# Gate products as whole half chunks behind every second step's scores, in place of two triples in two places of every step

## The edit

The change replaces the even spread of the 512 products over 260 places by a spread in whole half chunks. The first place of steps 0, 2, 4, ..., 126 gets 8 products (24 passes); the second place of those steps, and both places of the odd steps, get none. The evacuation, weight-split and weight-load steps follow from the same `bounds`. The two constants only move up in the file.

```diff
+GATE_SLOTS = 130
+SLOTS = 16 * ST
...
-GATE_SLOTS = 130
-SLOTS = 16 * ST
...
-        bounds = [PRODUCTS * i // (2 * GATE_SLOTS) for i in range(2 * GATE_SLOTS + 1)]
+        bounds = [min(KD * ((i + 3) // 4), PRODUCTS) for i in range(2 * GATE_SLOTS + 1)]
```

## The computation

```python
h = rms_norm(x, attn_norm[l])
proj = jnp.einsum('bsd,dc->bsc', h, w_in[l])          # gates: the last 4 * 1024 columns
...
y_fox = fox_attention(fq, fk, fv, ff + fox_f_bias[l])                 # 4 heads, causal
hm = mlstm_chunkwise(mq, mk, mv, mi + mlstm_i_bias[l], mf + mlstm_f_bias[l])   # 4 heads
y_swa = swa_attention(sq, sk, sv, swa_sinks[l], swa_bias)             # 8 heads, window of 128
g = jax.nn.sigmoid(gates.reshape(B, S, N_BRANCH, D_MODEL))
merged = (g[:, :, 0] * jnp.einsum('bsw,wd->bsd', y_fox, w_fox_out[l]) + ...)
```

## The kernel as it stood

| | before |
|---|---|
| median of 3 runs | 3925.29 us (3920.62 to 3925.54) |
| profiled execution: its own time | 3924.85 us |
| profiled execution: its span | 3923.1 us |
| granted TensorE clock, mean of the span | 0.911 |
| TensorE matmul (PE) busy, share of the span | 84% |
| VectorE (DVE) busy / ScalarE (ACT) busy | 34% / 32% |
| matmul passes of the gate products (tile `ga_gate`) | 1536, first at 2263.3 us, last at 2892.9 us |

### Profiler output for the unedited kernel

The page is one execution under the profiler, slowest core; times in us unless marked ns, Lnnn a source line. Parts: engine busy times, 40 slices in busy tenths (PEclk is TensorE's granted clock), DMA queues, the critical chain, the costliest instruction groups (busy, mean ns, idle before and its releaser), DMA issues. The chain is left out here.

```text
span 3923.1 us, 41114 instructions
## 1 busy us (share of the span) xinstructions
PE 3292.7 (84%) x15328; PEld 2596.6 (66%) x15328; DVE 1338.4 (34%) x1927; ACT 1261.8 (32%) x1910; POOL 564.0 (14%) x519
## 2 busy tenths in 40 slices
PE   3886799877755999936697599999997969999999
PEld 2762688765644667725576377777776758888787
DVE  3114777631533665543101222232246120000243
ACT  3112577631223666624311133333342120000111
POOL 1100000000123222221120000000000223333232
PEclk8998899988966999977898799999998979999999
DMA  2312322211033777742131022223244021111212
GB/s 82 112 29 68 79 74 50 70 49 43 22 124 112 291 280 277 274 150 78 62 96 59 12 84 76 65 77 101 81 164 158 25 86 53 43 53 43 81 49 75
DMA packets 248857, 373.33 MB, mean 95 GB/s; under 512 B 43929, under 2 KB 179262, under 8 KB 236418
## 3 DMA queue, kind: packets, MB, share of 16 engines
q1 hardware_dynamic: 214578, 290.38, 23.5%
q10 hardware_dynamic: 18064, 64.10, 4.3%
q0 software_dynamic: 16064, 16.83, 1.5%
HBM read 350.51 MB, written 84.14 MB: 111 GB/s over the span
## 5 line engine op out<-in xcount | busy, mean ns | idle before, releaser
L196 PE MATMUL up_acc<-ffn_h_high,up_ws_high 128*128 128x512 f32 x704 | 275.0, 391 | 13.8 <-DVE up_ws_low L2571 13.8
L198 PE MATMUL up_acc<-ffn_h_high,up_ws_low 128*128 128x512 f32 x704 | 274.8, 390 | 0.0
L197 PE MATMUL up_acc<-ffn_h_low,up_ws_high 128*128 128x512 f32 x704 | 274.8, 390 | 0.0
L2153 DVE TENSOR_TENSOR moe_wgu_low<-moe_raw,moe_wgu_high 128x2048 fp32r<-128x2048 f32 x94 | 211.2, 2288 | 182.7 <-ACT moe_wgu_high L2110 182.7
L196 PE MATMUL ga_gate<-attn_h_high,ga_ws_high 128*128 128x512 f32 x512 | 233.3, 456 | 0.0
L197 PE MATMUL ga_gate<-attn_h_low,ga_ws_high 128*128 128x512 f32 x512 | 205.3, 401 | 0.0
L198 PE MATMUL ga_gate<-attn_h_high,ga_ws_low 128*128 128x512 f32 x512 | 205.1, 401 | 0.0
L2110 ACT ACTIVATE moe_wgu_high<-moe_raw 128x2048 fp32r<-128x2048 f32 x94 | 174.4, 1906 | 42.9 <-PEq L1797 42.9
L2575 DVE TENSOR_TENSOR hidden<-X,up_acc 128x1024 f32 x22 | 26.9, 1221 | 454.9 <-ACT X L2564 454.9
L2078 PE MATMUL moe_down<-moe_raw_down,moe_ht 128*128 128x512 f32 x376 | 169.2, 593 | 1.7 <-ACT moe_ht L2143 1.7
L196 PEld LDWEIGHTS up_acc<-ffn_h_high,up_ws_high 128*128 128x128 f32 x704 | 132.8, 189 | 41.9 <-DVE up_ws_low L2571 14.2
(11 more groups left out here) (600 smaller groups left out, 7409.8 us busy)
## 6 DMA issues: line engine op xcount, KB each, us to landing
moe_raw<-in_w_expert_gate_dram SPq DMA_DIRECT2D x32, 1024.0 KB, 8.7
moe_raw<-in_w_expert_up_dram SPq DMA_DIRECT2D x32, 1024.0 KB, 10.7
moe_raw_down<-in_w_expert_down_dram SPq DMA_DIRECT2D x32, 1024.0 KB, 7.4
scratch_expert_rows<-moe_y ACTq DMA_DIRECT2D x47, 512.0 KB, 8.4
ga_w<-in_w_in_dram SPq DMA_DIRECT2D x32, 512.0 KB, 4.1
scratch_gates<-ga_stage SPq DMA_DIRECT2D x64, 256.0 KB, 3.2
X<-scratch_gates SPq DMA_DIRECT2D x32, 512.0 KB, 3.9
X<-in_w_gate_dram SPq DMA_DIRECT2D x22, 512.0 KB
```

Source lines behind the costliest of these rows:

```text
L196: nc.tensor.matmul(out, w[0], x[0], start=start, stop=False)
L197: nc.tensor.matmul(out, w[0], x[1], start=False, stop=False)
L198: return nc.tensor.matmul(out, w[1], x[0], start=False, stop=stop)
L2153: nc.vector.tensor_tensor(wgu[i % 2][1][:, :, m, :], raw[(2 * i + m) % RAW][:].rearrange("p (c n) -> p c n", n=FF), wgu[i % 2][0][:, :, m, ...
```

## On the chip

New time over old: 1.0452, so slower.

The changed kernel takes 4101.15 us (median of 4 runs, 4097.48 to 4102.93) against 3923.24 us: the ratio is 1.0452, with a 95% interval of 1.0434 to 1.0471. It is slower by 178 us, three times the loss that was forecast, and outside the range.

The account below looks back on a forecast made before the run. TensorE was taken to bound the stage; 70 us of exposed copies less 16 us of saved entries made +54 us, with 6 us counted for the clock, giving 3985 us against 3923.24, range 3948 to 4030.

Parts of the forecast that it names:

- TensorE bounds the stage: In the changed stage TensorE is busy 620 of 631 us, so whatever it gains or loses reaches the end.
- The copies are exposed: Between transposes and value products nothing covers the copy: 45 us lost in 64 window steps, 25 us in 32 fox steps.
- Fewer entries into gate work are a saving: Entries cost about 0.10 us; fox and window pairs go from four to one, saving 14 us, mLSTM pairs 2 us.
- The clock: In the stage, a granted clock nearer 0.93 than 0.97 would add up to 25 us; 6 us of it counted.
- The mLSTM steps cancel: In mLSTM pairs, the wait for VectorE to take the odd step's scores and the saved entry cancel.
- The strongest way to the other side: Gate work entries cost far more than 0.10 us, copies hide behind draining passes: about 3890 us; faster was given 0.07.

## Looking back

### Why the prediction was wrong

The direction was right and the size was not: a loss of 62 us was forecast, with at most 107 us in the range, and 178 us came. The main cause of the measured outcome, in the fox and window steps, is in two parts of about equal size: TensorE waits in the open for ScalarE's copies of the transposed probabilities (87 us), and these waits, together with the attention work of two steps in a row, let TensorE's clock fall to half for parts of the stage (about 73 us). A third part, 26 us, is in the mLSTM steps.

The sum can be walked by measured stretches, from the kernel before to the changed one. In fox and window steps together:

| step | fox + window us | difference |
|---|---|---|
| kernel before | 445.1 | |
| 12 gate passes behind the transposes of every step (copies covered) | 442.0 | -3.1 |
| the same 12 passes behind the scores of every step (copies exposed) | 529.4 | +87.4 |
| 24 passes behind every second step's scores, waits filled with useless passes (clock 0.98 and 0.99) | 525.6 | -3.8 |
| the changed kernel (clock 0.83 to 0.88) | 599.1 | +73.5 |
| mLSTM steps, kernel before to changed kernel: 187.2 to 212.9 | | +25.7 |

The differences add up to 179.7 us, which is what the stage lost (632.3 to 812.0 us). The two small ones say little: they hold 6 and 12 gate passes fewer (1.4 and 2.8 us), which fall in the mLSTM stretch instead.

1. **TensorE bounds the stage, so all that it gains or loses there counts.** Right: the rest of the kernel kept its times (behind the stage 1028 us before and 1026 us after).

2. **The copies are exposed.** The mechanism was right, the size too small: 70 us forecast, 87 us measured. In window steps 0.7 us a step was forecast and 0.79 us measured (275.5 to 325.8 us over 64 steps). In fox steps about 0.78 us was forecast and 1.16 us measured (166.5 to 203.6 us over 32 steps). For these the forecast counted the copy and one hop. It left out that the copy starts only when the last transpose has drained (ended), while a pass that does not need the result can start earlier: with eight transposes from 2346.20 us on, the kernel before issued its next gate pass at 2346.99 us, and its copy started at 2347.28 us, 0.29 us later.

```profile
2346.99 0.48 PE L196 MATMUL ga_gate<-attn_h_high,ga_ws_high 128*128 128x512 f32 x1
```

The other 0.1 us a step is not explained; the lower clock of the fox steps with the copies exposed (0.96 against 0.99) may be in it.

3. **Fewer entries into gate work are a saving.** The sign held and the size did not: 16 us was forecast, from 0.10 us an entry. With half the entries and the copies covered, the fox and window steps took 3 us less, at most about 0.03 us an entry, and the whole kernel 7 us less. Two single window steps show where the rest went. From scores to scores a step took 4.22 us before (2708.21 to 2712.43) and 4.17 us with 12 passes behind the transposes (2868.37 to 2872.54). The slow first pass behind the scores (0.33 us to the next) is gone, but the transposes now stand behind the scores and hold the next instruction 0.19 us (2869.00 to 2869.19) in place of 0.14. The idle time ahead of the weight load behind the scores, for which the profile shows no reason, is 0.33 us in both, whether a gate pass follows (first row, kernel before) or the transposes (second row, 12 passes behind them):

```profile
2708.83 0.19 PEld L196 LDWEIGHTS ga_gate<-attn_h_high,ga_ws_high 128*128 128x128 f32 x1 [0.33 <-issue]
2868.99 0.20 PEld L2816 LDWEIGHTS ga_turned<-ident,ga_p 128*128 128x128 f32 x2 [0.33 <-issue]
```

So part of the cost belongs to leaving the scores, and stayed.

4. **The clock.** This is the step that failed. 6 us was counted, and 25 us named as the most. The forecast treated the clock as a small correction that follows TensorE's idle share, read from a stretch at 0.93. In the changed kernel the clock was 0.88 in the fox and 0.83 in the window steps. With the waits filled by 276 useless passes the same schedule ran at 0.99 and 0.98, and these steps took 73.5 us less. Some 7 us of that may be something else, as the waits at the ends of heads fell from 14.3 to 7.4 us too. An estimate from the clocks fits: means of 0.88 and 0.83 between levels of 0.50 and 1.00 put 181 us of these steps at the lower level, against 17 us with the waits filled; if all of that was work, which takes about half as long at the upper level, some 82 us were lost, and less as far as it was waiting.

What brings the clock down in these steps is the combination. With the copies exposed in every step but gate passes in every step, it was 0.96 to 0.98. With bursts of 24 passes in every second step but the value products moved so that the wait for the copy fell from 51.6 to 9.3 us, it was 0.96 to 0.99. Only both together lowered it further, to 0.83 and 0.88. In one pair of window steps of the changed kernel, the scores ahead of the burst ran at a granted clock of 0.50 (1.2 GHz), and the clock stayed there for the first 5.28 us of the burst, whose passes followed each other at 0.42 us; then they did so at 0.23 us, at 1.00 (2.4 GHz). The Trainium skill, page "TensorE: Matmul & The Clock Gate", section "A second HAM failure mode: psum-queue depth-cycling", tells of a kernel in which TensorE idles briefly between groups of matmuls, often enough that its clock swings between the two levels. The traces here agree: in the changed kernel the recorded wait for a copy was 0.6 us on average (51.6 us over 86), and in the pair above the clock went from one level to the other. They add that such waits alone did not do it here: with gate passes in every step the same waits (52.7 us over 95) left the clock at 0.96 and 0.98.

5. **The mLSTM steps cancel.** Wrong: the forecast set the wait of an odd step's scores for VectorE against the saved entry, and these steps lost 26 us. That wait did not grow (6.4 us in all before, 6.6 us after). Two other things came. TensorE now waits ahead of the first products of each of the four heads, 10.5 us in all, where the kernel before had gate passes to do; for three of these waits the profile names no reason:

```profile
PE ga_turned L2837 <- issue: 8.4, 3, 2.8
PE ga_scores L2806 <- DVE swa_y L3006: 6.6, 7, 1.5
PE ga_turned L2837 <- DVE swa_y L3006: 2.1, 1, 2.1
```

And the clock went from 0.94 to 0.87. TensorE's idle time there grew by 11.4 us (6.8 to 18.2) and its busy time by 14.3 us (180.4 to 194.7), of which about 4 us are 18 more gate passes in the stretch; the 10 us that are left are, as an estimate, the clock's part. These steps have no copies. In the three other kernels that kept bursts in every second step they took 208 to 212 us at 0.88, and in both with gate passes in every step 183 to 185 us at 0.96. So the bursts are the cause there.

The strongest way to the other side, that entries cost far more than 0.10 us and the copies hide in the drain of passes, did not show: half the entries with covered copies gained 0.18% (0.09% to 0.28%), and the exposed copies cost 87 us.

### What to carry to other kernels

Independent matmuls that sit between a producer and its consumer did two jobs here: they covered the other engine's latency, and they kept TensorE's clock up. When such work is moved, price first every wait that it covered, from the start of the producer to the start of the consumer, drain included; then look for the longest run of short, waiting work that is left, and ask at which clock it and what follows will run. Spread filler over every step, in the place where a wait stands: here 12 passes behind the transposes of every step were 0.18% faster than 6 in each of two places, and 24 behind every second step's scores cost 4.5%.

### What was not expected of the hardware

- Adding 276 matmul passes made a kernel faster by 72 us (4101.15 to 4028.90 us), as they kept the granted clock at 0.98 and 0.99 where it had been 0.83 and 0.88.
- Waits or bursts alone left the clock at 0.95 and above in the fox and window steps. The loss of both together is more than the sum: in the window steps 97 us, against 46 us with the waits alone and 13 us with the bursts and most of the waits covered (each against the kernel before).
- The 0.33 us in which a weight load waits behind 32-bit scores of 256 columns stays when another instruction follows them; it was there with gate passes next (at 2708.83 us in the kernel before) and with transposes next (at 2822.29 us in the changed kernel).
